# A two-block transformer step: residual and mixer orders changed, inner raw weight pairs loaded from ScalarE's queue

**Profiler page.** The page is one execution under the profiler, slowest core; times in us unless marked ns, Lnnn a source line. Parts: engine busy times, 40 slices in busy tenths (PEclk is TensorE's granted clock), DMA queues, the critical chain, the costliest instruction groups (busy, mean ns, idle before and its releaser), DMA issues.

```text
span 1571.6 us, 23036 instructions
## 1 busy us (share of the span) xinstructions
PE 1554.9 (99%) x9758; PEld 1401.0 (89%) x9758; DVE 1099.0 (70%) x1264; ACT 669.4 (43%) x848; POOL 118.8 (8%) x106
## 2 busy tenths in 40 slices
PE   9999999999999999999999999999999999999998
PEld 7888888889999899889899889888988898998997
DVE  5898755688668567699667648646447886785675
ACT  4554275445445425445435425321223452452541
POOL 0100000020000000000000000354006000000000
PEclk9999999999999999999999999999999999999999
DMA  9544510222322322313323322333212222232231
GB/s 386 197 172 161 214 54 28 83 75 85 108 81 108 134 81 108 108 56 106 104 85 108 120 94 79 138 121 107 81 54 81 81 94 94 108 113 103 108 108 54
DMA packets 35878, 172.05 MB, mean 109 GB/s; under 512 B 3008, under 2 KB 5312, under 8 KB 26176
## 3 DMA queue, kind: packets, MB, share of 16 engines
q1 hardware_dynamic: 31424, 153.80, 27.4%
q0 software_dynamic: 4352, 16.78, 3.1%
HBM read 168.47 MB, written 2.10 MB: 109 GB/s over the span
## 4 chain that ended last, share of the span: by engine, by line
PE 82%; DVE 10%; DMA 3%; issue 2%; ACT 2%; POOL 0%; DVEq 0%; POOLq 0%; ACTq 0%; SPq 0%
PE bank L588 81%; DMA raw_pair<-in_ffn_in 3%; DVE form_slot L2548 3%; DVE sum_form L2542 1%; DVE raw_pair L2542 1%; DVE both L2495 1%; ACT form_slot L1738 1%; DVE x_form L2522 0%; DVE qd L2013 0%; DVE xT L2384 0%; ACT w_all L1407 0%; DVE hs L2506 0%; DVE y_ffn L2381 0%; DVE a_lo L2432 0%; DVE w_all L1935 0%
## 5 line engine op out<-in xcount | busy, mean ns | idle before, releaser
L588 PE MATMUL bank<-x_form,form_slot 128*128 128x256 f32 x4536 | 547.7, 283 | 3.4 <-ACT snap_a L1745 1.9
L588 PEld LDWEIGHTS bank<-x_form,form_slot 128*128 128x128 f32 x4536 | 545.9, 192 | 5.6 <-ACT snap_a L1745 2.5
L588 PE MATMUL bank<-g_slot,unit_slot 128*128 128x512 f32 (+1 forms) x1614 | 361.4, 385 | 0.0
L588 PEld LDWEIGHTS bank<-g_slot,unit_slot 128*128 128x128 f32 x1614 | 298.6, 188 | 60.1
L1738 ACT ACTIVATE form_slot<-raw_pair 128x1024 fp32r<-128x1024 f32 x135 | 140.4, 1054 | 235.2 <-PE bank L588 123.9
L588 PE MATMUL bank<-a_hi,w_all 128*128 128x512 f32 x768 | 233.8, 393 | 1.6 <-ACT a_hi L1848 0.9
L2548 DVE TENSOR_TENSOR form_slot<-raw_pair,form_slot 128x1024 fp32r<-128x1024 f32 x135 | 164.1, 1221 | 73.3 <-ACT form_slot L1738 73.2
L588 PEld LDWEIGHTS bank<-a_hi,w_all 128*128 128x128 f32 x768 | 143.1, 188 | 34.0 <-issue 3.8
L588 PE MATMUL bank<-a_lo,w_all 128*128 128x512 f32 x384 | 141.9, 390 | 0.2 <-DVE a_lo L2403 0.2
L1935 DVE TENSOR_TENSOR w_all<-w_raw,w_all 128x2048 fp32r<-128x2048 f32 x38 | 89.8, 2363 | 50.7 <-ACT w_all L1407 50.6
L1407 ACT ACTIVATE w_all<-w_raw 128x2048 fp32r<-128x2048 f32 x40 | 76.5, 1913 | 114.0 <-PE bank L588 114.0
(11 more groups left out here) (313 smaller groups left out, 1823.3 us busy)
## 6 DMA issues: line engine op xcount, KB each, us to landing
raw_pair<-in_ffn_in SPq DMA_DIRECT2D x54, 1024.0 KB, 5.1
w_raw<-in_ffn_out SPq DMA_DIRECT2D x24, 1024.0 KB, 5.0
mod_raw<-in_mod POOLq DMA_DIRECT2D x16, 1024.0 KB, 5.5
w_raw<-in_ffn_in SPq DMA_DIRECT2D x12, 1024.0 KB, 4.8
w_raw<-in_gla_in SPq DMA_DIRECT2D x10, 1024.0 KB, 5.4
w_raw<-in_mix_in SPq DMA_DIRECT2D x10, 1024.0 KB, 4.7
w_raw<-in_ffn_out SPq DMA_DIRECT2D x12, 768.0 KB, 4.2
mod_w<-in_mod SPq DMA_DIRECT2D x8, 1024.0 KB, 18.5
```

Source lines behind the costliest of these rows:

```text
L588: return pe.matmul(out, lhs, rhs, start=first, stop=last, skip_group_check=True)
```

**Timings so far.**

| | before |
|---|---|
| time, median of 3 | 1572.92 us (1571.53 to 1576.04) |
| time of the profiled execution | 1573.41 us, its span 1571.6 us |
| TensorE busy, mean granted clock | 1554.9 us (99%), 0.998 |
| VectorE busy | 1099.0 us (70%) |
| ScalarE busy | 669.4 us (43%) |
| GpSimd busy | 118.8 us (8%) |
| raw pair loads | 54 of 1024 KB, median 5.1 us to landing |
| 700 to 740 us: TensorE, VectorE busy | 39.74, 37.97 us |
| 740 to 760 us: TensorE, VectorE busy | 19.00, 18.55 us |

**Task.**

```python
# D = 1024, T = 512 tokens, context of 256 tokens, hidden width 2816, float32
h = modulate(rms_norm(lat, norm_g[0]), mod[0], mod[1])        # the context likewise
y = gla_mixer(h, h_ctx, ...)                                  # 4 heads, scans in both directions
lat = lat + mod[2] * rms_norm(y, norm_g[1])
h = modulate(rms_norm(lat, norm_g[2]), mod[3], mod[4])
lat = lat + mod[5] * rms_norm(swiglu(h, w_in, w_out), norm_g[3])
# second block
h = lat + 0.5 * swiglu_2(rmsnorm(lat, ffn1_norm), w1, w3, w2)
proj = rmsnorm(h, mix_norm) @ w_in
h = h + concat(pool_mixer(...), retention(...)) @ w_out
h = h + 0.5 * swiglu_2(rmsnorm(h, ffn2_norm), w1, w3, w2)
out = rmsnorm(h, final_norm)
```

**Modification.** In the stretches, the raw pair of every pair but the first of its stretch is loaded by ScalarE instead of the sync engine: the first half after form_upper of form 6, the second after the snapshot that follows it. In the two residual seams, VectorE's half splits of the weights and the mean square move behind other steps, and one group of sums on TensorE goes behind the first chunk of the next stage. In the mixer, the last context state product goes behind the turning of the first keys and two modulation products stand together. The number of keep_busy products is changed.

```diff
@@ -445,10 +445,9 @@
                         n = PAIRS_PER_FFN * f + i - PLAIN
                         for h in range(2):
                             if r:
-                                sp.wait_ge(form_lo, FORMS * (n - 1) + 5 + h)
-                            else:
-                                sp.wait_ge(hi_done[h], cnt.next(hi_done[h]))
-                                sp.wait_ge(lo_done[h], cnt.next(lo_done[h]))
+                                break
+                            sp.wait_ge(hi_done[h], cnt.next(hi_done[h]))
+                            sp.wait_ge(lo_done[h], cnt.next(lo_done[h]))
                             w = slice(h * UNIT // 2, (h + 1) * UNIT // 2)
                             sp.dma_start(raw_pair[h][:].rearrange("p u k o -> p u (k o)"),
                                          w_in[2 * i:2 * i + 2, :, w].rearrange("u p w -> p u w")).then_inc(raw_loaded[h], 16)
@@ -878,9 +877,6 @@
                 values_of_pair(3)
                 context_unit(h + 1)
             mod_map(5)
-            context_state(HG - 1)
-            filled[3] = filled[4] = False
-
             def turn_keys(h):
 
                 if h:
@@ -950,13 +946,18 @@
                     m.then_inc(o_turned, 1)
 
             for h in range(HG):
+                if h == 0:
+                    pe.wait_ge(ctx_tok, cnt.upto(ctx_tok, HG))
+                    pe.wait_ge(log_gate, cnt.upto(log_gate, 16))
                 turn_keys(h)
+                if h == 0:
+                    context_state(HG - 1)
+                    filled[3] = filled[4] = False
                 r_half(h, 0)
                 if h == 0:
                     mod_map(6)
+                    mod_map(7)
                 scores(h)
-                if h == 0:
-                    mod_map(7)
                 if h == 0:
                     pe.wait_ge(free[7], cnt.next(free[7]))
                     filled[7] = False
@@ -1008,7 +1009,6 @@
 
             def gla_sums():
 
-                keep_busy(4, 2)
                 pe.wait_ge(sum_step, cnt.next(sum_step, KD - 1))
                 wide_sums(4, dec_k[2], True, False)
                 keep_busy(0, 2)
@@ -1024,16 +1024,21 @@
 
                 pe.wait_ge(y_terms, 14 + 11)
                 wide_sums(0, dec_k[0], True, False)
-                keep_busy(3, 5)
+                keep_busy(3, 1)
                 pe.wait_ge(pair_out[1], cnt.now(pair_out[1]))
                 wide_sums(0, tmp[0], False, True).then_inc(sums_ready, 1)
                 pe.wait_ge(y_terms, 14 + 12)
                 wide_sums(6, dec_k[1], True, False)
-                pe.wait_ge(y_mixed, cnt.next(y_mixed, 2 * (KD - 1)))
-                wide_sums(6, tmp[1], False, True)
+                keep_busy(3, 2)
                 spread_roots(5, 0)
                 pe.wait_ge(sum_step, cnt.next(sum_step, KD - 1))
                 wide_sums(4, dec_k[2], True, False)
+                keep_busy(3, 5)
+
+            def ffn_last_sums():
+
+                pe.wait_ge(y_mixed, cnt.next(y_mixed, 2 * (KD - 1)))
+                wide_sums(6, tmp[1], False, True)
                 pe.wait_ge(y_squared, 3 * KD)
                 wide_sums(4, tmp[2], False, True).then_inc(sums_ready, 1)
 
@@ -1053,6 +1058,8 @@
                         m = mm(bank[2 * u + c][:], weights(u, k, c)[0], a_lo[:, k], False, k == KD - 1)
                         if k == KD - 1:
                             m.then_inc((silu_in, up_ready)[u], 1)
+                    if roots_at is not None and (u, k) == (0, 0):
+                        ffn_last_sums()
                     if (u, k) == roots_at:
                         spread_roots(4, 2 * PAIRS, roots_spread)
                 filled[0] = filled[1] = filled[2] = filled[3] = False
@@ -1060,7 +1067,7 @@
             gla_sums()
             keep_busy(3, 3)
             spread_roots(4, PAIRS)
-            keep_busy(0, 8)
+            keep_busy(0, 7)
 
             def ffn(f, up_after=None):
 
@@ -1744,6 +1751,13 @@
                         act.wait_ge(combined, reader)
                     nc.scalar.activation(dst[:], bank[b][:], ACT.Copy).then_inc(snapped, 1)
 
+                def load_raw(n, i, h):
+
+                    act.wait_ge(form_lo, FORMS * (n - 1) + 5 + h)
+                    w = slice(h * UNIT // 2, (h + 1) * UNIT // 2)
+                    nc.scalar.dma_start(raw_pair[h][:].rearrange("p u k o -> p u (k o)"),
+                                        a[f"ffn{f}_in"][2 * i:2 * i + 2, :, w].rearrange("u p w -> p u w")).then_inc(raw_loaded[h], 16)
+
                 def out_upper(q, jj):
 
                     s, (k0, k1) = jj % 2, OUT_PARTS[q]
@@ -1771,8 +1785,11 @@
                     if i == PLAIN:
                         product_hi(i - 1)
                     form_upper(q, r, i, 6)
+                    if not last:
+                        load_raw(n + 1, i + 1, 0)
                     snap(n, snap_w, 2, 4, 4 * n - 2)
                     if not last:
+                        load_raw(n + 1, i + 1, 1)
                         form_upper(q, r + 1, i + 1, 0)
                     snap(n, snap_c, 0, 5, 4 * n - 1)
                     if not last:
@@ -2215,8 +2232,8 @@
             middle_parts(0)
             less_middle(1)
             mod_parts(11, 14)
+            context_values(3)
             split_lo(0)
-            context_values(3)
             split_lo(1)
             context_state_out(3)
 
@@ -2350,17 +2367,14 @@
                 if half:
                     m.then_inc(lo_done[s], 1)
 
-            def residual_roots(n):
+            def y_root(n):
 
                 dve.wait_ge(sums_ready, cnt.next(sums_ready))
                 V.tensor_scalar(col4[:, 0:PAIRS], wide((6, 0)[n]), 1.0 / D, EPS, ALU.mult, ALU.add).then_inc(var_done, 1)
-                lo_half(1, 0)
-                if n:
-                    lo_half(1, 1)
+
+            def x_mean_square(n):
+
                 dve.wait_ge(root_done, cnt.next(root_done))
-                if n:
-                    dve.wait_ge(roots_ready, cnt.next(roots_ready))
-                    y_by_root(1, 0)
                 dve.wait_ge(sums_ready, cnt.next(sums_ready))
                 q, r = ssq[:, 0:PAIRS], root4[:, 0:PAIRS]
                 before = x_var[:] if n == 0 else col4[:, PAIRS:2 * PAIRS]
@@ -2372,8 +2386,6 @@
                 V.tensor_tensor(q, q, r, ALU.mult).then_inc(dve_step, 1)
                 dve.wait_ge(dve_step, cnt.next(dve_step))
                 V.scalar_tensor_tensor(col4[:, c0:c0 + PAIRS], q, 1.0 / D, before, ALU.mult, ALU.add).then_inc(var_done, 1)
-                if n == 0:
-                    dve.wait_ge(roots_ready, cnt.next(roots_ready))
 
             def y_by_root(n, m):
 
@@ -2390,9 +2402,11 @@
                     y_terms_of(0, m, (y_squared, 2 * m + 1), 2 * m + 2)
                 if n < 3:
                     split_lo(n % 2)
-            residual_roots(0)
-            for m in range(3):
-                y_by_root(0, m)
+            y_root(0)
+            x_mean_square(0)
+            dve.wait_ge(roots_ready, cnt.next(roots_ready))
+            y_by_root(0, 0)
+            lo_half(1, 0)
             dve.wait_ge(root_done, cnt.next(root_done))
             dve.wait_ge(roots_ready, cnt.next(roots_ready))
 
@@ -2413,9 +2427,11 @@
                 cnt.expect(scaled)
 
             norm_mod(0)
+            y_by_root(0, 1)
+            lo_half(1, 1)
+            lower_mod(0)
             norm_mod(1)
-            lower_mod(0)
-            lo_half(1, 1)
+            y_by_root(0, 2)
             lower_mod(1)
             y_by_root(0, 3)
             for m in range(2, KD):
@@ -2731,7 +2747,7 @@
                         split_lo(0)
                     if f == 0:
                         y_terms_at(CPU * p)
-                        if p != 2:
+                        if p < 2:
                             y_terms_at(CPU * p + 1)
                     elif f == 1 and p < 3:
                         x_lower(CPU * p, next_gains)
@@ -2739,13 +2755,21 @@
 
             ffn(0)
 
-            residual_roots(1)
+            y_root(1)
+            lo_half(1, 0)
+            dve.wait_ge(roots_ready, cnt.next(roots_ready))
+            y_by_root(1, 0)
+            cnt.expect(pair_out[1])
+            y_terms_of(1, KD - 1, None, None)
             x_lower(0, lambda m: col("ffn1_g", m))
+            lo_half(1, 1)
             y_by_root(1, 1)
             for m in range(2, KD + 1):
                 if m < KD:
                     y_by_root(1, m)
                 x_lower(m - 1, lambda m: col("ffn1_g", m))
+                if m == 2:
+                    x_mean_square(1)
             dve.wait_ge(root_done, cnt.next(root_done))
             ffn(1, lambda m: col("ffn1_g", m), lambda m: col("mix_g", m))
             for m in (6, 7):
```

**Forecast.** The prediction took TensorE as the bound, busy 1554.9 of 1571.6 us. Loads were to lose 20 + 6 = 26 us, less 1 for the seams, giving 1598 us, range 1574 to 1617.

**Outcome.** The edit cost 2.0% of the run time.

The changed kernel takes 1603.56 us (median of 4, 1602.31 to 1604.11) against 1572.8 us for the kernel before (median of 4, 1571.53 to 1576.04): 30.8 us more, a ratio of 1.0195 with a 95% interval of 1.0183 to 1.0207. The profiled execution took 1602.31 us, its span is 1600.5 us, and the mean granted clock is 0.997, as it was before (0.998). So the clock explains nothing here.

A forecast was written before the change was run, and what follows sets the result against it.

The forecast's parts named there:

- the loads close a loop: Inside stretches: ScalarE's waits for both halves, 0.48 and 0.44 us, come one 20 us period after VectorE's wait.
- The size of the loads' share, 26 us: Raw pair loads inside stretches: about 2.2 us lost for each of 9 pairs, 0.5 to 1 us per stretch's first; 20 + 6.
- two of its terms: Inner pair loads: halves requested 3.9 and 1.8 us later, and TensorE wanting the third form about 1.7 us after VectorE delivers it.
- The first request sets when the second half is there: Inner pair loads: landings stay 2.84 us apart, so both halves come about 3.9 us later.
- The first pair inside a stretch costs little, 0.5 to 1 us: First pair loaded inside each stretch: 0.5 to 1 us lost, because the slack is larger there.
- The seams gain 0 to 1 us: Residual seams: about 0.5 us gained behind the mixer; before the second block little or nothing; together 0 to 1 us.
- both sides of this exchange: Second block's seam: splitting one half brings the pair about 0.7 us forward; moved sums and six fillers less two give it back.

**Why the prediction was right in its direction and size, and where its steps were not.**

The main cause of the 30.8 us is that the first half of each inner weight pair (one loaded inside a stretch) is asked for too late: 3.05 us behind the moment when its buffer is free for the first inner pair of a stretch of four or three, 1.35 us for every further one (0.6 to 1.3 us in a stretch of two), against 0.03 us in the kernel before. Moved alone into the kernel before, the loads cost 25.4 us (ratio 1.0167, 1.015 to 1.0184). With the loads on the sync engine and only the request held back as long, it was 24.7 us (1.0154, 1.0137 to 1.0171); with the loads on ScalarE's queue but at earlier places, 4 us (1.0023, 1.0014 to 1.0033). Holding back only the first half's request by its own waits cost 29.4 us, only the second's 7.6 us. It is the moment of the request, not the engine that makes it.

Two things come together. The turn is the time from VectorE's first sum of an inner pair to its first sum of the next; TensorE needs 20.2 us for a pair. The lead is how long before TensorE reaches the first inner pair VectorE starts that pair's first sum. The table has, from the traces, the mean of the nine turns of the three stages, the mean time from the first request to the landing of the second half in them, and the mean lead in the six stretches of four and three.

| kernel | over before, us | turn, us | first request to second landing, us | lead, us |
|---|---|---|---|---|
| before | | 21.15 | 8.64 | 5.39 |
| changed | 30.8 | 22.57 | 8.88 | 2.90 |
| only the orders changed | 2.5 | 21.13 | 8.62 | 5.43 |
| only the loads moved to ScalarE | 25.4 | 22.45 | 8.76 | 2.74 |
| loads on ScalarE, earlier | 4.0 | 21.18 | 8.67 | 5.37 |
| sync engine, both requests late | 24.7 | 22.48 | 8.93 | 2.80 |
| sync engine, first half held back | 29.4 | 22.44 | 8.89 | 2.23 |
| sync engine, second half held back | 7.6 | 20.97 | 8.60 | 3.18 |

Before the change a turn is already 1 us longer than TensorE's pace on average, and the lead of 5.4 us pays for it: TensorE waits 3.4 us in all for form products. After it the lead is 2.9 us and a turn 2.4 us longer than the pace, and TensorE waits 24.0 us. The run with the shorter lead and the old turn (second half held back) puts the lead alone at 7.6 us; that the rest of the loss, some 18 us of the 25, goes with the longer turn is an estimate from these differences.

Point by point:

- **That the loads close a loop, and that TensorE can't hide their delay: right, once the lead is used up.** The prediction read it from two short waits of ScalarE for the halves, 0.48 and 0.44 us, one turn of 20 us after VectorE's wait for the same data. The turn from the third to the fourth pair of the first stage's stretch of four grew from 20.0 to 22.2 us, the nine turns on average from 21.15 to 22.57 us.
- **The size of the loads' share, 26 us: right, but two of its terms missed and cancelled.** The prediction let the requests come behind the end of the last form copy and of the snapshot, 3.9 and 1.8 us late. In fact ScalarE's queue issued the first before the copy ahead of it in program order had run: the request stands at 499.58, the snapshot and the copy before it start at 500.37 and 500.85. What held it was VectorE's product of the pair before, which an earlier copy waits for, and it came 1.35 us late, in all nine turns; the second came with form 5's low part (499.29 + 1.22 = 500.51, request at 500.57) or at most 0.8 us behind it. Against that the prediction granted 1.7 us of slack in every turn. Slack there is only once, as the lead; a turn that takes 21.15 us on average under a pace of 20.2 us has none to give. The turn grew by 1.4 us on average, 1.35 of them from the request. So a delay 2.6 us too large and a slack that isn't there in each turn came out at about the right sum; that is luck.
- **The first request sets when the second half is there: right, and shown.** The prediction read it from landings 2.84 us apart. With only the first request held back in the turns the second half landed 8.89 us after it, against 8.64 us in the kernel before, where the second request lay 2.27 us behind the first instead of 1.1; so it came late with the first, and 29.4 us were lost. The Trainium skill, "DMA: Bandwidth & Descriptors", "Issuing engines are not separate DMA queues", says that transfers started by different engines run on the same 16 DMA engines and interleave. By that statement a change of queue moves no data sooner or later by itself. The runs agree: late requests cost the same from either queue, 1.0154 and 1.0167.
- **The first pair inside a stretch costs little, 0.5 to 1 us: right by itself, but it missed what this pair passes on.** Stretches of two pairs, which have no other inner pair, lost 0.23, 1.44 and 2.27 us in the three stages. In the stretches of four and three TensorE waits at the first inner pair only in the second stage, 1.3 us each. But its delay takes 2.5 us from the lead, and the pairs behind it pay for that.
- **The seams gain 0 to 1 us: wrong.** With the loads back on the sync engine the orders alone cost 2.5 us (1.0015, 1.0005 to 1.0025). Behind the mixer the first pair did start earlier, at 327.13 instead of 327.39 us, but the split and the residual now stand ahead of the first low parts. TensorE waits there for a_lo three times, 0.9 us in all, where it waited 0.18 us for a_lo and 0.40 us for a weight's low part before, and the first form product starts at 373.27 instead of 372.20. Behind the first feed-forward stage the wait for a_hi fell from 0.92 to 0.63 us. But the sums (16 matmuls, 1.95 us) now stand behind the first chunk, and fillers of 1.28 us ahead of it; from the start of the last output products to the next form product it takes 98.17 us instead of 97.46. The prediction named both sides of this exchange and weighed the early start too high.

The rows of that second seam after, TensorE's timeline: fillers, the first chunk with its wait, and the sums behind it.

```profile
688.55 1.28 PE L587 MATMUL bank<-ones 128*128 128x128 f32 x10
...
690.47 1.16 PE L587 MATMUL bank<-a_hi,w_all 128*128 128x512 f32 x4 [0.63 <-ACT a_hi L1865]
...
691.91 1.95 PE L587 MATMUL bank<-ones,both 128*128 128x128 f32 x16
```

In the mixer the exchange is even. TensorE starts the next projection 3.2 us earlier (179.19 instead of 182.41 us), then waits 1.98 us for a modulation sum that it now needs sooner, and starts the products after the next at 193.80 us, where the kernel before starts them at 193.78.

Open stays why the orders and the loads together cost 3 us more than the sum of both alone; the intervals allow that it is nothing.

**What to carry to other kernels.**

When a buffer's reload is part of a loop, write down the turn: from data there to buffer free, from free to request, from request to landing. Do it for every turn, not for one: here they ranged from 20.0 to 22.1 us in the same kernel. If the turn is as long as the bottleneck engine's pace or longer, each tenth of a microsecond before the request is paid in every turn, once the lead with which the loop begins is used up. In this kernel it did not matter which queue made the request. Before moving a load into a compute engine's program, look which waits stand ahead of it there: those waits, not the instructions' running times, delay it.

**What the runs showed of the hardware that was not expected.**

- ScalarE's queue issued a load ahead of the running of earlier activations: request at 499.58 us, the snapshot before it in the program at 500.37, the copy before it at 500.85. Only waits ahead of the request held it.
- Two loads of 1 MB: the landing of the second followed the first request more than its own. In the nine turns it came 8.64 us after the first request where the second lay 2.27 us behind it (7.62 to 9.75), and 8.89 us where it lay 1.1 us behind (8.26 to 9.69). Between these spacings, moving the second request towards the first gained nothing. Where it lay 5.9 us behind (first inner pairs of the long stretches, second half held back) the landing came 10.98 us after the first request.
- The same loads land later in the second feed-forward stage: 9.2 to 9.8 us after the first request in the turns of the kernel before, against 7.6 to 8.9 us in the first stage and 7.7 to 8.7 us in the third. Why is open.
- Holding back the first half alone (29.4 us) costs more than holding back both (24.7 us). The turns are the same (22.44 and 22.48 us); the traces differ at the first inner pair of the long stretches, where the requests lie 0.42 instead of 2.9 us apart and the second half lands 8.96 instead of 8.38 us after the first request, and the lead is 2.23 instead of 2.80 us. Why it lands later there is open.
